# A transformer layer on eight cores: the adaLN weights read as every fourth row of four units

## The chip, the cores and the metric

The program runs on the 8 cores of one Trainium2 chip. The metric is device time of the slowest core in microseconds. Each core computes 64 of the 512 tokens and streams all the weights (280 MB) from its own copy in the chip's memory.

## The reference

One layer of a trunk: multi-head latent attention with a block-causal mask, then a squared-ReLU MLP. Both are sandwiched in RMSNorms and modulated by the conditioning vector c (adaLN). Model width D = 2048, hidden width 8192, all float32. What matters here:

```
c_act = silu(c)                                          # (1, 2048)
shift, scale, gate = split(c_act @ w_ada + b_ada, 3)     # w_ada (2048, 3 * 2048), one for each of 2 sub-layers
h = rmsnorm(x, g_pre) * (1 + scale) + shift
x = x + gate * rmsnorm(fn(h), g_post)                    # fn: attention, then relu(h @ w_up)**2 @ w_down
```

The product c_act @ w_ada is a sum over 2048 rows of w_ada, each times one silu factor. The order of the rows in this sum is free, if each row meets its own factor.

## The kernel before

**Units.** Every weight is cut on the host into units of 128 partitions x 2048 floats (1 MB, 8 KB a partition): 96 of w_ada ("ada"), 64 of w_up, 64 of w_dn, 16 of w_wo, some of the attention's. SyncE (SP) issues one transfer a unit, in the fixed list ORDER, into the ring `raw` of 14 buffers. `source(x)` (L233 to L238) says where a unit lies in memory. For ada, up and the others it is one contiguous megabyte. For "dn" it is every fourth row of a block of four units: partition p of unit i reads row 4p + i of the block's 512 rows of 8 KB, so the rows of one transfer lie 32 KB apart, and four transfers in a row cover the 4 MB.

**What holds SP back.** Before it issues unit u it waits until unit u - 14 has been read (`read`), and from the first w_uq on also until unit u - 3 has landed (`FLYING`, L344 to L348; the wait itself is in `filled`, L301). Up to the first w_uq up to a dozen transfers stand in the queue; from there three are in flight. The list holds 8, 8, 8 and 9 ada units, each followed by one w_cq and one w_ckv, then 5 ada units, then ada units that alternate with w_uq and w_uk, runs of 8, 5, 5 and 4 of them around w_uv, one for each two w_wo, two ahead of the MLP, 12 more inside its first steps and 4 at the very end. In the MLP four w_up and four w_dn units alternate; near the end eight w_up units follow one another, and then twelve w_dn units.

**adaLN.** An ada unit holds 2 x 128 rows of 1024 columns. Eight units (16 blocks of 128 rows, all 2048) make one set, whose column sums are eight columns of 128 outputs. VectorE (DVE) works through them: `ada(n)` (L656 to L681) multiplies each half of a unit by one silu factor per partition, `csil[:, 0, row]`, and adds it to `acc` (L675, L678). TensorE (PE) then sums over partitions (`col_sum`, L948), and DVE adds the bias (`columns`, L687). Two units of the first set, numbers 2 and 4, are summed by PE itself (`unit_sum`, L958). The last four units are multiplied by PE at the end (`late_gate`, L1264) with factors that `c_wide` (L900) holds spread. All of these take the factor of row 128 t + p from partition p, column t of `csil[:, 0, :]`.

**The start.** ScalarE (ACT) and DVE compute silu(c) (L401, L649 to L651), PE spreads two rows (L965, L967) and sums the squares of x (L970), DVE computes the rotary angles (`angles`, `reduced`, L702 to L716), and then ada units are worked through as they land.

Of the kernel before, what the change touches and what calls it, by code (L numbers as in the profile page):

```python
# [26 lines left out]
ALU = mybir.AluOpType  # L27
# [3 lines left out]
P = 128  # L31
CORES = 8
D = 2048
KT = D // P
TOK = 512
OWN = TOK // CORES
# [29 lines left out]
LATE = 4  # L66
# [82 lines left out]
def trunk(nc, xt, x_own, pos, mask, params, kv_gain, units, out):  # L149
    ctx = ExitStack()  # L150

    def sb(name, shape, dt=F32):
        return ctx.enter_context(nc.sbuf_tensor(name, shape, dt))

    def sem(name):
        return ctx.enter_context(nc.semaphore(name))
# [19 lines left out]
    wide = sb("wide", [P, 512])  # L176
    mask_u = sb("mask_u", [P, P], F32R)
    ident = sb("ident", [P, P])
# [5 lines left out]
    gain = sb("gain", [P, 2, KT])  # L184
    gcol = sb("gcol", [P, KT])
    csil = sb("csil", [P, 2, KT])
    stat = sb("stat", [P, 64])
    ps = ctx.enter_context(nc.psum_tensor("ps", [P, 8, 512], F32))

# [38 lines left out]
    c_wide = area[3][:, 1024:1024 + 2 * LATE * OWN].rearrange("p (r q) -> p r q", q=OWN)  # L228
# [4 lines left out]
    def source(x):  # L233

        kind, i = x
        if kind == "dn":
            return units[kind][4 * (i // 4):4 * (i // 4) + 4].rearrange("u p n -> (u p) n").rearrange("(p u) n -> u p n", u=4)[i % 4]
        return units[kind][i]  # L238

# [16 lines left out]
    def parts_of(x):  # L256

        slot = PART[x] % SPLIT
        return split[:, slot, 0, :], split[:, slot, 1, :]

    def tiled_by_four(v):

        return v.rearrange("p (m k) -> p k m", k=4)

    def tiled(v, n):
# [10 lines left out]
    consts, ones_done, dve_own = sem("consts"), sem("ones_done"), sem("dve_own")  # L276
    c_exp, ada_step, col_ps, col_done = sem("c_exp"), sem("ada_step"), sem("col_ps"), sem("col_done")
    c_done, pe_ada = sem("c_done"), sem("pe_ada")
    sq_done, sq_ps, rms_sd, rms_inv, xn_done = (sem(n) for n in ("sq_done", "sq_ps", "rms_sd", "rms_inv", "xn_done"))
    h_mod, h_used, ang_done, trig_done, mask_done = (sem(n) for n in ("h_mod", "h_used", "ang_done", "trig_done", "mask_done"))  # L280
    cq_sq, cq_sd, cq_inv, cq_out, cqt_ps, cq_done = (sem(n) for n in ("cq_sq", "cq_sd", "cq_inv", "cq_out", "cqt_ps", "cq_done"))
# [11 lines left out]
    up_out, ut_ps, relu_done, sqr_done, hid_hi, hid_lo = (sem(n) for n in (  # L293
        "up_out", "ut_ps", "relu_done", "sqr_done", "hid_hi", "hid_lo"))
    res_up, sq_fold, c_spread, late_ps = sem("res_up"), sem("sq_fold"), sem("c_spread"), sem("late_ps")
    out_done, out_put = sem("out_done"), sem("out_put")

    def filled(eng, x):
# [28 lines left out]
    def sum_bank(a):  # L327

        return 6 if a < 10 else free_bank(GATE2_SUMS + a - 10)
# [303 lines left out]
    def _(dve):  # L633
        own = [0]
        V = nc.vector

        def link(op_):
# [2 lines left out]
            op_.then_inc(dve_own, 1)  # L640
            dve.wait_ge(dve_own, own[0])

        V.memset(eps_col, EPS)
        V.memset(ones[:], 1.0).then_inc(ones_done, 1)
        dve.wait_ge(pos_full, 16)
# [3 lines left out]
        link(V.tensor_scalar(csil[:, 1, :], csil[:, 1, :], 1.0, None, ALU.add))  # L649
        link(V.reciprocal(csil[:, 0, :], csil[:, 1, :]))  # L650
        V.tensor_tensor(csil[:, 0, :], pcol[:, C_C:C_C + KT], csil[:, 0, :], ALU.mult).then_inc(c_done, 1)  # L651
        dve.wait_ge(c_done, 1)

        done = [0]

        def ada(n):  # L656

            for u in range(done[0], done[0] + n):
                if u in PE_ADA:
                    continue  # L660
                a, i = divmod(u, ACC_UNITS)
                src = filled(dve, ("ada", u)).rearrange("p (k n) -> p k n", k=2)
                for k in (0, 1):
                    row, to = 2 * i + k, acc[:, a % 2, :]
                    if row == 0 and a == ACCS - 1:
                        dve.wait_ge(col_ps, a - 1)
                        link(V.tensor_tensor(tiled(to, 8), ident[:].unsqueeze(1).broadcast_to([P, 8, P]),
                                             pcol[:, C_BIAS + 8 * a:C_BIAS + 8 * a + 8].unsqueeze(2).broadcast_to([P, 8, P]),
                                             ALU.mult))
                    if row == 0 and a < ACCS - 1:  # L670
                        if a == 1:
                            dve.wait_ge(sq_ps, KT)
                        if a >= 2:
                            dve.wait_ge(col_ps, a - 1)
                        op_ = V.tensor_scalar(to, src[:, k], csil[:, 0, 0:1], None, ALU.mult)  # L675
                    else:
                        dve.wait_ge(ada_step, 2 * ADA_BEFORE[u] + k)
                        op_ = V.scalar_tensor_tensor(out=to, in0=src[:, k], scalar=csil[:, 0, row:row + 1], in1=to,  # L678
                                                     op0=ALU.mult, op1=ALU.add)
                    op_.then_inc(ada_step, 1)  # L680
            done[0] += n  # L681
# [17 lines left out]
        def angles():  # L699

            dve.wait_ge(row_ps, 1)
            V.tensor_scalar(ang, ps[:, 0, :], pcol[:, C_FREQ:C_FREQ + 1], None, ALU.mult).then_inc(pos_used, 1)  # L702
            dve.wait_ge(pos_used, 1)

        def reduced():

            cos, sin = slice(0, 64), slice(64, 128)
            V.tensor_scalar(turns[sin], ang[sin], 1.0 / turn, None, ALU.mult)
            link(V.tensor_scalar(turns[cos], ang[cos], 1.0 / turn, 0.25, ALU.mult, ALU.add))
            link(V.tensor_scalar(turns, turns, magic, None, ALU.add))  # L710
            link(V.tensor_scalar(turns, turns, -magic, None, ALU.add))
            for n, c in enumerate((c1, c2, turn - c1 - c2)):
                link(V.scalar_tensor_tensor(out=angle, in0=turns, scalar=-c, in1=angle if n else ang,
                                            op0=ALU.mult, op1=ALU.add))
            link(V.tensor_scalar(angle[cos], angle[cos], 0.25 * turn, None, ALU.add))
            V.tensor_scalar(angle, angle, edge, -edge, ALU.min, ALU.max).then_inc(ang_done, 1)  # L716

        def normed(j):
# [2 lines left out]
            dve.wait_ge(own_ps, j + 1)  # L721
            V.tensor_tensor(four, four, wide[:].unsqueeze(1).broadcast_to([P, 4, TOK]), ALU.mult).then_inc(xn_done, 1)

        angles()
        reduced()
        ada(2)
        dve.wait_ge(rms_sd, 1)
        V.reciprocal(wide[:], wide[:]).then_inc(rms_inv, 1)
# [34 lines left out]
        for i in (4, 5):  # L763
# [6 lines left out]
            op_ = V.tensor_tensor(pair_sin[64:128, a], v[0:64], sin[64:128], ALU.mult)  # L770
# [3 lines left out]
        for r in range(4):  # L774
            rows, cols = slice(32 * r, 32 * r + 32), slice(OWN * (r % 2), OWN * (r % 2) + OWN)
# [46 lines left out]
        for q in range(1, 4):  # L822
# [4 lines left out]
                               in1=pcol[:, C_PRE + KT:C_PRE + KT + 8], op0=ALU.add, op1=ALU.mult)  # L827
# [13 lines left out]
        for n in range(4):  # L841
# [4 lines left out]
                               in1=pcol[:, C_PRE + KT + 8:C_PRE + 2 * KT], op0=ALU.add, op1=ALU.mult)  # L846
# [47 lines left out]
        for step in STEPS[1:]:  # L894
            kind, c = step
            if step == ("up", GATE2_ROWS):
                post = C_POST + KT
                V.tensor_copy(gcol[:, 8:16], pcol[:, post + 8:post + 16])
                link(V.tensor_tensor(gcol[:, 0:8], vec[:, GATE2:GATE2 + 8], pcol[:, post:post + 8], ALU.mult))
                V.tensor_copy(c_wide, csil[:, 0, KT - 2 * LATE:KT].unsqueeze(2).broadcast_to([P, 2 * LATE, OWN])).then_inc(c_spread, 1)  # L900
            if kind == "up" and 0 <= c - GATE2_ROWS < 4:
                diagonals(1, c - GATE2_ROWS)
            for i in range(4):
                x = (kind, 4 * c + i)
                if x == EDGE:
                    for n in range(4):
                        piece_lo_of(x, n)
                elif is_split(x):
                    lo(x)
                if i == 1 and step in PARTS_IN:  # L910
                    hidden_lo(PARTS_IN[step])
            if kind == "dn" and c + 1 == GATE2_SUMS:
                columns(10)
            ada(ada_after(*step))
# [24 lines left out]
    def _(pe):  # L939
        M = nc.tensor.matmul  # L940
# [11 lines left out]
        def unit_sum(u):  # L952

            src = filled(pe, ("ada", u)).rearrange("p (k n) -> p k n", k=2)
            for k in (0, 1):
                row = 2 * (u % ACC_UNITS) + k
                for i in range(8):
                    op_ = M(ps[:, sum_bank(0), i:i + 1], src[:, k, i * P:(i + 1) * P], csil[:, 0, row:row + 1],  # L958
                            start=u == PE_ADA[0] and row % 2 == 0 and i == 0, stop=False)
            op_.then_inc(pe_ada, 1)  # L960

# [3 lines left out]
        M(ps[:, 0, :], ones[0:1, :], pos_f, start=True, stop=True).then_inc(row_ps, 1)  # L965
        pe.wait_ge(kv_full, 16)
        M(ps[:, 1, :], ones[0:1, :], kv_row[0:1, :], start=True, stop=True).then_inc(row_ps, 1)  # L967
        for k in range(KT):
            pe.wait_ge(sq_done, k + 1)
            M(ps[:, 7, :], ones[:], sq_ring[:, k % 2, :], start=k == 0, stop=k == KT - 1).then_inc(sq_ps, 1)  # L970
# [3 lines left out]
        for k in range(KT):  # L974
            op_ = nc.tensor.transpose(ps[0:OWN, 2 + k // 4, k % 4 * P:(k % 4 + 1) * P], feat[:, k, 0:OWN], ident[:])
            if k % 4 == 3:
                op_.then_inc(own_ps, 1)
        pe.wait_ge(c_done, 1)
        for u in PE_ADA:
            unit_sum(u)  # L980
        pe.wait_ge(pos_used, 1)
# [2 lines left out]
        for j in range(4):  # L984
# [3 lines left out]
            for i in range(4):  # L988
                k = 4 * j + i
# [40 lines left out]
        for h in range(HEADS):  # L1030
            i, n = divmod(h, 4)
# [342 lines left out]
```

## Time and profile before

| | us |
|---|---|
| median of 3 runs (853.8 to 859.06) | 854.59 |
| the profiled execution | 859.03 |
| its span, slowest core (5) | 856.5 |
| its span, fastest core (6) | 842.2 |
| PE busy / DVE busy / ACT busy | 713.3 / 560.2 / 319.9 |
| moved from memory | 279.54 MB, 327 GB/s over the span |

The median is that of whole executions; the profile is one execution, whose slowest core's trace the page shows. "GB/s" in a stretch counts the packets that started in it; "DMA share" is the mean busy share of the core's 16 DMA engines. Matmuls of float32 leave two records for each instruction.

### The profile page before, as it was taken

What the parts mean: (1) busy time and instruction counts of PE and PEld (TensorE: products, weight loads), DVE (VectorE), ACT (ScalarE), POOL (GpSimd) and SP (SyncE); (2) the same over time, 40 slices, a digit from 0 to 9 for tenths busy, and PEclk for the clock granted to TensorE, in tenths of its full rate; (3) what the DMA queues carried; (4) which work ended last, traced back from release to release, by engine and by line L of the source; (5) the groups of instructions that cost most, each with busy time, mean ns of one, the idle gap of its engine ahead of it and who ended that gap; (6) DMA issues with size and microseconds to landing.
All of it is one profiled execution on the core that took longest, in us unless ns stands there. A gap on an engine that the chain in (4) does not pass through costs nothing.

```text
span 856.5 us, 7139 instructions; the slowest of 8 cores (842.2 to 856.5 us)
## 1 busy us (share of the span) xinstructions
PE 713.3 (83%) x2588; PEld 441.8 (52%) x2588; DVE 560.2 (65%) x471; ACT 319.9 (37%) x335; POOL 5.0 (1%) x18
## 2 busy tenths in 40 slices
PE   5977986988799999999587977677878787888887
PEld 2733333378657674533355655544556554555564
DVE  3766767666477583524678779776666776766675
ACT  2440011031211120000546544445556665555663
POOL 1000000000000000000000000000000000000000
PEclk9868888899997888787679889998999999999989
DMA  9999999999999999999999999999999999999997
GB/s 274 338 338 336 331 335 343 303 319 318 324 323 328 329 334 324 333 334 336 329 340 334 336 328 330 337 324 341 338 335 332 335 332 336 330 331 321 327 331 254
DMA packets 39256, 280.53 MB, mean 328 GB/s; under 512 B 4403, under 2 KB 4787, under 8 KB 5302
## 3 DMA queue, kind: packets, MB, share of 16 engines
q1 hardware_dynamic: 38832, 279.72, 98.5%
q8 instruction: 20, 0.33, 0.1%
q10 hardware_dynamic: 390, 0.36, 0.1%
q14 instruction: 14, 0.11, 0.1%
HBM read 279.54 MB, written 0.52 MB: 327 GB/s over the span
## 4 chain that ended last, share of the span: by engine, by line
DMA 55%; PE 32%; DVE 7%; ACT 3%; issue 2%; SPq 1%; ACTq 0%; DVEq 0%
DMA raw<-w_dn 18%; DMA raw<-w_up 18%; DMA raw<-w_ada 12%; PE ps L1114 8%; DMA raw<-w_ckv 4%; PE ps L1078 4%; PE ps L1055 4%; DVE split L858 3%; DVE acc L678 2%; PE ps L1091 2%; DMA raw<-w_uk 2%; PE ps L1167 2%; PE ps L996 2%; PE ps L970 2%; PE ps L1168 2%
## 5 line engine op out<-in xcount | busy, mean ns | idle before, releaser
L858 DVE TENSOR_TENSOR split<-raw,split 128x2048 fp32r<-128x2048 f32 x111 | 253.3, 2291 | 113.9 <-ACT split L541 113.8
L541 ACT ACTIVATE split<-raw 128x2048 fp32r<-128x2048 f32 x111 | 211.2, 1911 | 153.0 <-DMA raw<-w_up 78.1
L678 DVE SCALAR_TENSOR_TENSOR acc<-raw,csil,acc 128x1024 f32<-128x1024 f32 x169 | 216.9, 1283 | 56.5 <-DMA raw<-w_ada 50.1
L1167 PE MATMUL ps<-split,small 128*128 128x512 f32 x256 | 106.2, 415 | 34.5 <-DVE split L858 34.3
L1167 PE MATMUL ps<-split,h_parts 128*128 128x512 f32 x192 | 88.6, 461 | 52.2 <-DVE split L858 49.2
L1168 PE MATMUL ps<-split,small 128*128 128x512 f32 x256 | 101.6, 397 | 0.0
L1167 PEld LDWEIGHTS ps<-split,h_parts 128*128 128x128 f32 x192 | 41.4, 216 | 83.6 <-issue 42.0
L1168 PE MATMUL ps<-split,h_parts 128*128 128x512 f32 x192 | 83.4, 434 | 0.0
L1167 PEld LDWEIGHTS ps<-split,small 128*128 128x128 f32 x256 | 48.9, 191 | 59.7 <-issue 51.0
L1114 PE MATMUL ps<-raw,heads 128*64 128x512 f32 x128 | 68.7, 702 | 0.0
L996 PE MATMUL ps<-raw,feat 128*128 128x512 f32 x128 | 64.2, 647 | 0.0
L1185 PE MATMUL ps<-raw,feat 128*64 128x512 f32 x128 | 58.6, 600 | 0.0
L1168 PEld LDWEIGHTS ps<-split,small 128*128 128x128 f32 x256 | 48.9, 191 | 8.9 <-issue 0.2
L996 PEld LDWEIGHTS ps<-raw,feat 128*128 128x128 f32 x128 | 25.0, 206 | 42.1 <-issue 42.1
L1168 PEld LDWEIGHTS ps<-split,h_parts 128*128 128x128 f32 x192 | 41.5, 216 | 8.2
L429 ACT ACTIVATE feat<-feat,vec,gain 128x512 f32<-128x512 f32 x16 | 11.7, 802 | 86.7 <-DVE gain L690 86.7
L1114 PEld LDWEIGHTS ps<-raw,heads 128*64 128x64 f32 x128 | 20.1, 158 | 46.4 <-issue 46.4
L948 PE MATMUL ps<-ones,acc 128*128 128x1 f32 x176 | 26.0, 277 | 14.7 <-DVE acc L678 14.7
L948 PEld LDWEIGHTS ps<-ones,acc 128*128 128x128 f32 x176 | 25.8, 231 | 20.8 <-DVE acc L678 12.5
L687 DVE TENSOR_TENSOR vec<-ps,pcol 128x8 f32<-128x8 f32 x11 | 1.8, 163 | 51.5 <-PE ps L948 51.5
L1078 PE MATMUL ps<-work_p,latent 128*128 128x256 f32 x128 | 34.3, 436 | 0.0
L1185 PEld LDWEIGHTS ps<-raw,feat 128*64 128x64 f32 x128 | 16.3, 138 | 34.2 <-issue 34.2
(176 smaller groups left out, 629.9 us busy)
## 6 DMA issues: line engine op xcount, KB each, us to landing
raw<-w_ada SPq DMA_DIRECT2D x95, 1024.0 KB, 10.0
raw<-w_up SPq DMA_DIRECT2D x64, 1024.0 KB, 9.5
raw<-w_dn SPq DMA_DIRECT2D x64, 1024.0 KB, 9.3
raw<-w_wo SPq DMA_DIRECT2D x16, 1024.0 KB, 9.4
raw<-w_uq SPq DMA_DIRECT2D x6, 1024.0 KB, 9.8
feat<-xt SPq DMA_DIRECT2D x4, 1024.0 KB, 11.5
raw<-w_cq SPq DMA_DIRECT2D x4, 1024.0 KB, 34.2
raw<-w_ckv SPq DMA_DIRECT2D x4, 1024.0 KB, 34.0
```

Source lines behind the costliest of these rows:

```text
L541: A(parts_of(x)[0], src, ACT.Copy).then_inc(hi_done, 1)
L678: op_ = V.scalar_tensor_tensor(out=to, in0=src[:, k], scalar=csil[:, 0, row:row + 1], in1=to, op0=ALU.mult, op1=ALU.add)
L858: V.tensor_tensor(low, src, high.bitcast(F32), ALU.subtract).then_inc(lo_done, 1)
L948: op_ = M(ps[:, sum_bank(a), i:i + 1], acc[:, a % 2, i * P:(i + 1) * P], ones[:, 0:1], start=a > 0, stop=a > 0 or i == 7)
L970: M(ps[:, 7, :], ones[:], sq_ring[:, k % 2, :], start=k == 0, stop=k == KT - 1).then_inc(sq_ps, 1)
L996: op_ = M(ps[:, t, :], feat[:, k, t * P:(t + 1) * P], w_kv[:, i, :], start=first, stop=last)
L1055: M(o, qp[:, k, p * P:(p + 1) * P], ckv_t[:, k, :], start=k == 0, stop=False)
L1078: op_ = M(o, ckv[:, k, rc * P:(rc + 1) * P], p_t[:, k, 256 * g:256 * g + 256], start=k == 0, stop=k == TT - 1)
L1114: op_ = M(ps[0:OWN, n, :], qn[:, h, :], w[:, blocks[n]], start=h == 0, stop=h == HEADS - 1)
L1167: M(o, st, low[:, cols], start=first, stop=False)
L1168: return M(o, st, high[:, cols], start=False, stop=last)
L1185: op_ = M(ps[0:OWN, 2 + c % 2, :], h2_f[:, 4 * i + k, :], w[:, blocks[k]], start=False, stop=False)
```

## The change

`source` gives ada units the pattern that dn units have: unit i of a block of four is every fourth row of the 4 MB, at a pitch of 32 KB. What lands in partition p of unit i of a block is thus another row of w_ada, and needs another silu factor. The host's arrays stay as they are. A block of four units holds rows 1024 b to 1024 b + 1023 of a set (b = 0, 1); its row of 8 KB number r = 4p + j holds, for k = 0, 1, the matrix row 128 (2 (r div 128) + k) + r mod 128 of the block. So the new table `c_set[p, (b, j, k)]` takes its factor from partition (4p + j) mod 128 of `csil` and from column 8b + 2 (p div 32) + k.

It is built once. DVE writes four 0/1 matrices into the scratch tile `wide` (`selectors`: for each j every fourth column of the identity, four times side by side), PE multiplies each with `csil` into PSUM bank 6 (`every_fourth`), and DVE copies the right columns for each 32 partitions (`c_by_set`). All readers of the factors then read `c_set`.

```diff
+    c_set = sb("c_set", [P, KT])
...
     def source(x):
         kind, i = x
-        if kind == "dn":
+        if kind in ("dn", "ada"):
             return units[kind][4 * (i // 4):4 * (i // 4) + 4].rearrange("u p n -> (u p) n").rearrange("(p u) n -> u p n", u=4)[i % 4]
         return units[kind][i]
...
+    def every_fourth(j):
+        return wide[:, P * j:P * j + P]
...
+        def selectors():
+            to = wide[:].rearrange("p (j g m) -> p j g m", j=4, g=4)
+            src = ident[:].rearrange("p (m j) -> p j m", j=4)
+            for g in range(4):
+                V.tensor_copy(to[:, :, g], src).then_inc(select_done, 1)
...
-        dve.wait_ge(c_done, 1)
...
-                        op_ = V.tensor_scalar(to, src[:, k], csil[:, 0, 0:1], None, ALU.mult)
+                        op_ = V.tensor_scalar(to, src[:, k], c_set[:, 0:1], None, ALU.mult)
...
-                        op_ = V.scalar_tensor_tensor(out=to, in0=src[:, k], scalar=csil[:, 0, row:row + 1], in1=to,
+                        op_ = V.scalar_tensor_tensor(out=to, in0=src[:, k], scalar=c_set[:, row:row + 1], in1=to,
...
+        def c_by_set():
+            dve.wait_ge(c_turned, 1)
+            turned = ps[:, 6, 0:4 * KT].rearrange("p (j b x) -> p b j x", j=4, b=2)
+            to = c_set[:].rearrange("p (b j k) -> p b j k", b=2, j=4)
+            for g in range(4):
+                rows = slice(32 * g, 32 * g + 32)
+                V.tensor_copy(to[rows], turned[rows, :, :, 2 * g:2 * g + 2]).then_inc(c_set_done, 1)
+            dve.wait_ge(c_set_done, 4)
+
+        dve.wait_ge(consts, 13)
+        selectors()
         angles()
         reduced()
+        c_by_set()
         ada(2)
...
+        pe.wait_ge(select_done, 4)
+        pe.wait_ge(c_done, 1)
+        for j in range(4):
+            op_ = M(ps[:, 6, KT * j:KT * j + KT], every_fourth(j), csil[:, 0, :], start=True, stop=True)
+        op_.then_inc(c_turned, 1)
         for k in range(KT):
             pe.wait_ge(sq_done, k + 1)
...
-        pe.wait_ge(c_done, 1)
+        pe.wait_ge(c_set_done, 4)
         for u in PE_ADA:
             unit_sum(u)
```

`unit_sum` and `c_wide` change from `csil[:, 0, ...]` to `c_set[:, ...]` in the same way.

The order of DVE's instructions at the start, before (`work_q` holds the angles, `csil` the silu):

```order
L651 TENSOR_TENSOR csil<-pcol,csil 128x16
L702 TENSOR_SCALAR work_q<-ps,pcol 128x512
L708 TENSOR_SCALAR work_q<-work_q 64x512
L709 TENSOR_SCALAR work_q<-work_q 64x512
L710 TENSOR_SCALAR work_q<-work_q 128x512
L711 TENSOR_SCALAR work_q<-work_q 128x512
L713 SCALAR_TENSOR_TENSOR work_q<-work_q 128x512 x3
L715 TENSOR_SCALAR work_q<-work_q 64x512
L716 TENSOR_SCALAR work_q<-work_q 128x512
L675 TENSOR_SCALAR acc<-raw,csil 128x1024
```

and in the changed kernel (`c` is the tile `c_set`):

```order
L665 TENSOR_TENSOR csil<-pcol,csil 128x16
L655 COPY wide<-ident 128x4x32 x4
L714 TENSOR_SCALAR work_q<-ps,pcol 128x512
L720 TENSOR_SCALAR work_q<-work_q 64x512
L721 TENSOR_SCALAR work_q<-work_q 64x512
L722 TENSOR_SCALAR work_q<-work_q 128x512
L723 TENSOR_SCALAR work_q<-work_q 128x512
L725 SCALAR_TENSOR_TENSOR work_q<-work_q 128x512 x3
L727 TENSOR_SCALAR work_q<-work_q 64x512
L728 TENSOR_SCALAR work_q<-work_q 128x512
L743 COPY c<-ps 32x16 x4
L687 TENSOR_SCALAR acc<-raw,c 128x1024
```

Four copies come in behind the silu, and four small ones between the angles and the first ada step.

PE's first instructions, before (`acc` holds the squares of x, `ident` turns x, L958 is `unit_sum`, L948 `col_sum`):

```order
L965 MATMUL ps<-work_q,ones 128x512
L967 MATMUL ps<-work_q,ones 128x512
L970 MATMUL ps<-acc,ones 128x512 x16
L975 MATMUL ps<-ident,feat 64x128 x16
L958 MATMUL ps<-csil,raw 128x1 x32
L948 MATMUL ps<-ones,acc 128x1 x8
```

and in the changed kernel:

```order
L990 MATMUL ps<-work_q,ones 128x512
L992 MATMUL ps<-work_q,ones 128x512
L996 MATMUL ps<-csil,wide 128x16 x4
L1000 MATMUL ps<-acc,ones 128x512 x16
L1005 MATMUL ps<-ident,feat 64x128 x16
L983 MATMUL ps<-c,raw 128x1 x32
L973 MATMUL ps<-ones,acc 128x1 x8
```

Four products stand ahead of the sums of squares; nothing else moves.

## Rows read from the trace of the kernel before

**Rows 1.** The page of the slowest core: its head, bytes by slice, the chain by engine.
```profile
span 856.5 us, 7139 instructions; the slowest of 8 cores (842.2 to 856.5 us)
...
GB/s 274 338 338 336 331 335 343 303 319 318 324 323 328 329 334 324 333 334 336 329 340 334 336 328 330 337 324 341 338 335 332 335 332 336 330 331 321 327 331 254
...
DMA 55%; PE 32%; DVE 7%; ACT 3%; issue 2%; SPq 1%; ACTq 0%; DVEq 0%
```

**Rows 2.** DMA issues: destination<-source, engine, count, KB each, median us to landing.
```profile
raw<-w_ada SPq DMA_DIRECT2D x95, 1024.0 KB, 10.0
raw<-w_up SPq DMA_DIRECT2D x64, 1024.0 KB, 9.5
raw<-w_dn SPq DMA_DIRECT2D x64, 1024.0 KB, 9.3
```

**Rows 3.** SP's own waits: who waited for what: us in total, times, longest.
```profile
SPq L301 <- DMA raw<-w_ada: 175.2, 58, 19.6
```

**Rows 4.** Stretches of core 0: busy us of five engines, PEclk, DMA share, GB/s.
```profile
165.00:391.00 226.00, 199.69 (x937) 130.42 (x936) 129.19 (x152) 37.99 (x87) 0.00 (x0) 0.96 1.00 329
400.00:830.00 430.00, 329.00 (x1172) 216.63 (x1171) 303.76 (x195) 235.85 (x177) 0.00 (x0) 0.94 1.00 333
```

**Rows 5.** The same view, core 5.
```profile
165.00:391.00 226.00, 214.50 (x905) 140.92 (x905) 124.28 (x145) 38.21 (x87) 0.00 (x0) 0.85 1.00 325
400.00:830.00 430.00, 338.97 (x1196) 222.19 (x1195) 308.00 (x204) 235.95 (x184) 0.00 (x0) 0.93 1.00 333
```

**Rows 6.** The same view, core 7.
```profile
165.00:391.00 226.00, 204.72 (x948) 132.25 (x947) 132.45 (x155) 38.04 (x87) 0.00 (x0) 0.96 1.00 335
400.00:830.00 430.00, 332.59 (x1184) 220.70 (x1184) 305.53 (x194) 235.60 (x175) 0.00 (x0) 0.93 1.00 335
```

**Rows 7.** Four short stretches of core 0, same columns.
```profile
114.00:140.00 26.00, 24.16 (x48) 8.64 (x48) 19.03 (x15) 2.65 (x4) 0.00 (x0) 0.88 1.00 338
227.00:249.00 22.00, 22.00 (x95) 13.45 (x95) 13.53 (x20) 5.53 (x11) 0.00 (x0) 1.00 1.00 337
774.00:785.00 11.00, 8.98 (x37) 7.19 (x38) 7.82 (x6) 6.46 (x6) 0.00 (x0) 1.00 0.99 323
800.00:822.00 22.00, 19.95 (x82) 13.96 (x81) 17.68 (x12) 15.25 (x13) 0.00 (x0) 1.00 1.00 340
```

**Rows 8.** The same four stretches of core 7.
```profile
114.00:140.00 26.00, 24.55 (x59) 10.20 (x60) 18.35 (x16) 2.93 (x4) 0.00 (x0) 0.87 1.00 335
227.00:249.00 22.00, 22.00 (x86) 13.84 (x86) 13.38 (x19) 4.97 (x10) 0.00 (x0) 0.92 1.00 337
774.00:785.00 11.00, 8.99 (x30) 4.79 (x30) 5.94 (x6) 5.39 (x5) 0.00 (x0) 1.00 0.98 337
800.00:822.00 22.00, 17.65 (x74) 12.80 (x73) 17.64 (x12) 15.28 (x13) 0.00 (x0) 1.00 1.01 337
```

**Rows 9.** Timeline of DVE at the start: start us, us, line, operation, count, [idle before].
```profile
8.48 0.17 DVE L651 TENSOR_TENSOR csil<-pcol,csil 128x16 f32<-128x16 f32 x1
10.26 0.75 DVE L702 TENSOR_SCALAR work_q<-ps,pcol 128x512 f32<-128x512 f32 x1 [1.60 <-PE ps L965]
...
15.49 0.43 DVE L716 TENSOR_SCALAR work_q<-work_q 128x512 f32<-128x512 f32 x1
22.06 0.75 DVE L675 TENSOR_SCALAR acc<-raw,csil 128x1024 f32<-128x1024 f32 x1 [6.14 <-DMA raw<-w_ada]
```

**Rows 10.** Timeline of PE at the start, same columns.
```profile
9.94 1.91 PE L967 MATMUL ps<-work_q,ones 1*128 1x512 f32 x2
13.05 17.60 PE L970 MATMUL ps<-acc,ones 128*128 128x512 f32 x32 [1.21 <-ACT acc L410]
```

**Rows 11.** Timeline of POOL: the last of its constants.
```profile
4.61 0.19 POOL L385 MEMSET mask_u<- 1x128 f32 x1
```

**Rows 12.** Groups by line: count | busy us, mean ns of one | idle before.
```profile
L958 PE MATMUL ps<-csil,raw 128*128 128x1 f32 x64 | 10.6, 302 | 0.0
```

More of the change, by code:

```diff
@@ L278, in trunk @@
     c_done, pe_ada = sem("c_done"), sem("pe_ada")
+    c_turned, c_set_done = sem("c_turned"), sem("c_set_done")
     sq_done, sq_ps, rms_sd, rms_inv, xn_done = (sem(n) for n in ("sq_done", "sq_ps", "rms_sd", "rms_inv", "xn_done"))
@@ L295, in trunk @@
     res_up, sq_fold, c_spread, late_ps = sem("res_up"), sem("sq_fold"), sem("c_spread"), sem("late_ps")
+    select_done = sem("select_done")
     out_done, out_put = sem("out_done"), sem("out_put")
@@ L899, in _ @@
                 link(V.tensor_tensor(gcol[:, 0:8], vec[:, GATE2:GATE2 + 8], pcol[:, post:post + 8], ALU.mult))
-                V.tensor_copy(c_wide, csil[:, 0, KT - 2 * LATE:KT].unsqueeze(2).broadcast_to([P, 2 * LATE, OWN])).then_inc(c_spread, 1)
+                V.tensor_copy(c_wide, c_set[:, KT - 2 * LATE:KT].unsqueeze(2).broadcast_to([P, 2 * LATE, OWN])).then_inc(c_spread, 1)
             if kind == "up" and 0 <= c - GATE2_ROWS < 4:
@@ L957, in unit_sum @@
                 for i in range(8):
-                    op_ = M(ps[:, sum_bank(0), i:i + 1], src[:, k, i * P:(i + 1) * P], csil[:, 0, row:row + 1],
+                    op_ = M(ps[:, sum_bank(0), i:i + 1], src[:, k, i * P:(i + 1) * P], c_set[:, row:row + 1],
                             start=u == PE_ADA[0] and row % 2 == 0 and i == 0, stop=False)
```

## The prediction, as put on record before the changed kernel ran

> **What bounds the kernel now.** I read the page first, then the DMA issues, then SP's own waits, then the stretches of all eight cores, and last the start of DVE's and PE's timelines. The page's row of bytes by slice never falls to idle: 274 GB/s in the first slice, 254 in the last, and between 303 and 343 in the other 38 [rows 1]. In the long stretches the DMA share reads 1.00, and the cores' rates there lie between 325 and 335 GB/s [rows 4 to 6]. The chain of waits gives DMA 55% and PE 32% [rows 1], but PE's part only means that some waits were traced through PE: the transfers went on under them at the same rate. So the stream of 1 MB units (266 of them in `raw` and the four of `xt`) sets the time, and a unit that takes one per cent less or more of the stream moves the end by as much. SP waits 58 times for the third ada unit back, 175.2 us in all [rows 3]: that is the rule of three transfers in flight, not a lack of buffers.
>
> **The stream's price, kind by kind.** The change swaps the address pattern of the 96 ada units, 96 x 1.049 MB = 101 MB of the 280. The trace of before has both patterns: w_up, w_ada and the rest are read from contiguous megabytes, w_dn already in rows of 8 KB at 32 KB. Four short stretches lie inside runs of one kind on every core: 114:140 and 227:249 inside nine ada units in a row, 774:785 inside the last eight w_up, 800:822 inside the last twelve w_dn. Means over the eight cores (core 0 first and core 7 last are shown, [rows 7, 8]):
> - ada, with a dozen transfers queued (114:140): 338.4 GB/s, core 0 338 and core 7 335. 1.0486 MB / 338.4 = 3.099 us a unit.
> - ada, three in flight (227:249): 330.9, 337 and 337: 3.169 us.
> - w_up, contiguous, three in flight (774:785): 329.3, 323 and 337: 3.184 us.
> - w_dn, at a pitch, three in flight (800:822): 335.1, 340 and 337: 3.129 us.
>
> So the pitched kind is the quicker of the last two by 0.055 us a unit (1.7%). Its median from issue to landing says the same, 9.3 against 9.5 us with three in flight [rows 2]; the 10.0 of ada holds the long queue at the start and can't be compared. Core 7 shows no difference at all between w_up and w_dn (337, 337), so the effect is small and not on every core.
>
> **Term 1, the 58 ada units with three in flight** (96 less the 38 that are issued before the first w_uq). Each goes from 3.169 to the pitched 3.129: 58 x 0.040 = 2.3 us less. Bounds: 0, if core 7's equality is the rule; 58 x 0.055 = 3.2 us less; and the other way the page's slices of 318 to 319 GB/s [rows 1], the lowest that last for more than one slice, 3.297 us: 58 x 0.128 = 7.4 us more.
>
> **Term 2, the 38 ada units of the deep queue.** No pitched unit runs with a dozen queued, so this price is bounded. With the long queue contiguous units do better than with three in flight (3.099 against 3.169), so there is less to win: the upper gain is 38 x 0.055 = 2.1 us, nothing is the middle, pitched units that keep 3.129 cost 38 x 0.030 = 1.1 us, and at 318 GB/s 38 x 0.198 = 7.5 us more. I take nothing: the two neighbours lie on either side of it.
>
> **Term 3, what is added at the start.** DVE: four copies (`selectors`, 128x4x32 of `ident` into `wide`) behind the silu. They need POOL's thirteenth constant, which is there at 4.80 us [rows 11]; DVE ends L651 at 8.65 and then waits for PE until 10.26 [rows 9]. A 128x16 operation takes 0.17 us there and a 128x512 one 0.43 [rows 9]: four cost 0.7 to 1.7 us against 1.6 us of idle time. Behind `reduced` come four copies of 32x16 (`c_by_set`), 0.17 us each, 0.7 us after 15.92, and a wait for PE's four products. Then DVE stood idle for 6.14 us until ada unit 0 landed at 22.06 [rows 9]. The cover is that idle time; without it 1 to 2 us would go to each ada step behind. Queued behind the new wait are only ada(2) and the norm of x, and nobody waits for these before 22 us.
> PE: four products of 128x16 after L967. The nearest row is L958, a 128x1 product: 10.6 us of busy time for 64 records, two to an instruction, so 0.33 us an instruction and 1.3 us for four [rows 12]. L967 ends at 11.85 and L970 begins at 13.05, after 1.21 us of waiting for ACT [rows 10]. So the sums of squares start 0.1 to 0.6 us late. They pass it on to `wide`, to DVE's norm and to the first column sum, and then to SP's release of a buffer; there the queue of a dozen units (about 40 us) stands between this and an empty stream. I cost it at nothing, at most 0.6 us. `unit_sum` and `ada` read other columns of another small tile of the same shape: nothing. The removed wait of DVE for c_done, nothing. SP issues the same number of transfers in the same order, 128 rows of 8 KB each as before; the last unit, in two halves, has rows of 4 KB at 32 KB instead of at 8 KB: two transfers, nothing.
>
> **Sum.** -2.3 + 0 + 0 = -2.3 us. The profiled execution took 859.03 us (span 856.5 and 2.5 around it), which gives 856.7; it was the slowest of the three. Against the median of 854.59 the sum is 852.3; I say **852.5**. About 1%, 8.5 us, is what can be told from no change.
>
> **A rule against it.** The last row of [rows 7] shows pitched rows of w_dn at 340 GB/s. The Trainium skill (DMA: Bandwidth & Descriptors, Latency and other measured facts) says that row pitches of large powers of two slow a copy, with 207 GB/s at 512 KiB, and advises a padded pitch or contiguous tiles. At 207 GB/s a unit would take 5.07 us and this kernel an estimated 96 x 1.9 = 185 us more. By that rule the trace disagrees for 32 KB, the pitch used here; I give the figure no weight, only the direction.
>
> **The rivals.**
> - *The pitch lifts whatever shares the memory with it, faster.* For it: with none pitched, the stretch 165:391 runs at 331.4 GB/s as a mean of eight cores (329 on core 0, 335 on core 7), and 400:830, where 64 of about 142 units are pitched, at 334.0 (333, 335) [rows 4, 6]; on the slowest core 325 against 333 [rows 5]. If pitch alone does this, a stream that is all pitched gains 1.75% by the means and 5.5% by core 5. Ada units are 58% of the units in 165:391, 75% of the first 165 us and 11% of the rest. By the means: 2.3 + 2.2 + 0.9 = 5.4 us, 849; by core 5: 7.2 + 6.8 + 2.8 = 16.8 us, 838. I name 844, the middle, over 1% faster. Against it: the two stages differ in more than the pattern, core 7 shows nothing, and 114:140 reached 338.4 with nothing pitched.
> - *Pitched rows collide when many are in flight, slower.* Place: the 38 ada units before the first w_uq, and the mixed stretch behind, where ada alternates with contiguous kinds. Price: 318 GB/s for all ada units, 7.5 + 7.4 = 14.9 us, 869.5. It decides from the point where ada units run below 325 GB/s on average (8.5 us / 96 = 0.089 us over some 3.14). For it: each row of a unit then starts 32 KB behind the last instead of 8, and no row shows the deep queue with such addresses. Against it: w_dn holds 335 through twelve units in a row.
> - *The order of rows does nothing*, as the byte count and packet size stay: 854.5.
>
> **Chances.** Forecast 0.58, the lift 0.22, collisions 0.14, nothing 0.06. From them: faster by over 1% 0.23 (the lift, less its weak half, and a little of the forecast's own spread), within 1% 0.62, slower by over 1% 0.15. The range takes in the lift's middle, and of the collisions the deep queue alone (854.6 + 7.5): **843 to 863**.
>
> **What the new profile would show.** Right: w_ada's stretches with three in flight at about 335 GB/s, 114:140 still at 335 to 340, w_ada's median landing after the start down to 9.3, DVE's first ada step still at about 22 us behind some 4 us of idle time, L970's successor at most 0.6 us later, and the same stretches of w_up and w_dn unchanged. The lift: 165:391 at 336 or more on core 5 also between ada units. Collisions: 114:140 below 325. The forecast is wrong if the slices at the start move by more than 2%, if the w_up stretch moves too, or if DVE's ada steps begin later than 23 us.

## The result

Over 22 executions each, the changed kernel takes 852.51 us (850.17 to 855.43) and the kernel before 854.57 us (852.63 to 859.06): 2.06 us less. The ratio of the runs is 0.9973, 95% interval 0.9963 to 0.9983, so 1.5 to 3.2 us less. That is a quarter of one per cent: clear of no difference at all, but within the 1% that the prediction called no change. In a few executions on the chips of the experiments below the cores of one die show a granted clock of 0.78 to 0.85 and the time is 3 to 7 us longer; they are counted in the medians and ratios, three in e2 and two in e9, whose ratios they raise.

The page of the changed kernel: head, GB/s in 40 slices of the span, the chain of waits by engine.

```profile
span 848.4 us, 7164 instructions; the slowest of 8 cores (840.9 to 848.4 us)
...
GB/s 264 335 346 339 319 341 338 338 328 332 336 338 332 338 338 326 336 329 333 335 336 338 333 333 341 335 339 333 328 335 338 329 330 336 328 332 336 336 341 249
...
DMA 79%; PE 13%; DVE 5%; ACT 1%; issue 1%; SPq 0%; ACTq 0%; DVEq 0%
```

The slices between the first and the last now lie between 319 and 346, and the hollow of 303 to 319 in slices 8 to 10 of [rows 1] is gone. The page of before shows core 5 and this one core 2, each the slowest of its execution. The chain gives DMA 79% instead of 55%; that is how the waits happened to be traced back, since the transfers ran through in both.

Before the stretches are compared, a warning stands on the two profiled executions. The one of before took 859.03 us, as long as the longest of its 22 (859.06); the one of after took 850.17, the shortest of its 22. They lie 8.9 us apart, and the two kernels 2.1. Three quarters of what the two traces show between them is the difference of two executions, not of two kernels.

The four short stretches of core 0, which answer to [rows 7] (busy us of PE, PEld, DVE, ACT and POOL, PEclk, DMA share, GB/s):

```profile
114.00:140.00 26.00, 24.55 (x54) 9.86 (x55) 19.98 (x17) 2.93 (x4) 0.00 (x0) 0.87 1.00 339
227.00:249.00 22.00, 22.00 (x82) 12.39 (x81) 15.03 (x23) 5.86 (x12) 0.00 (x0) 0.96 1.01 341
774.00:785.00 11.00, 9.18 (x30) 5.06 (x31) 6.80 (x6) 6.22 (x4) 0.00 (x0) 1.00 0.98 337
800.00:822.00 22.00, 16.67 (x70) 12.07 (x69) 17.06 (x10) 14.03 (x10) 0.00 (x0) 1.00 1.00 335
```

and of core 7, which answer to [rows 8]:

```profile
114.00:140.00 26.00, 23.78 (x48) 8.49 (x48) 21.26 (x18) 2.94 (x4) 0.00 (x0) 0.91 1.01 340
227.00:249.00 22.00, 22.00 (x80) 12.63 (x80) 14.44 (x23) 5.84 (x12) 0.00 (x0) 0.94 1.01 335
774.00:785.00 11.00, 9.51 (x32) 4.93 (x30) 6.42 (x5) 5.14 (x5) 0.00 (x0) 1.00 1.01 325
800.00:822.00 22.00, 18.44 (x78) 13.54 (x76) 17.32 (x12) 14.25 (x11) 0.00 (x0) 1.00 1.00 340
```

Means over the eight cores, before and after: 338.4 and 341.0 GB/s (114:140, ada, long queue), 330.9 and 339.1 (227:249, ada, three in flight), 329.3 and 332.8 (774:785, w_up, whose pattern is as it was), 335.1 and 337.5 (800:822, w_dn, likewise). (Transfers issued just before a stretch still land in it, so 227:249 also holds the end of one w_uk unit.) The ada stretch with three in flight rose most, by 2.5%; but both kinds that the change doesn't touch rose too, by 1.1% and 0.7%, as is to be expected between two such executions.

The slowest core of before, core 5, answers to [rows 5] with

```profile
165.00:391.00 226.00, 216.04 (x915) 143.40 (x913) 122.00 (x143) 38.32 (x87) 0.00 (x0) 0.84 1.00 334
400.00:830.00 430.00, 342.88 (x1229) 227.14 (x1228) 314.67 (x208) 243.41 (x190) 0.00 (x0) 0.94 1.00 337
```

334 and 337 instead of 325 and 333. The median time from issue to landing of w_ada in 165:391, where three are in flight, is 9.5 us before (core 5):

```profile
raw<-w_ada SPq DMA_DIRECT2D x41, 1024.0 KB, 9.5
```

and after (core 2):

```profile
raw<-w_ada SPq DMA_DIRECT2D x41, 1024.0 KB, 9.3
```

That is the fall that was forecast, but kinds that the change doesn't touch fell too: over the whole execution w_up from 9.5 to 9.4 us and w_dn from 9.3 to 9.2.

The start of DVE's timeline (start us, us, line, operation, count, [idle before]), which answers to [rows 9]:

```profile
9.21 0.41 DVE L660 CAST work_q<-work_q 1x512 f32<-1x512 int32 x1 [8.18 <-DMA work_q<-pos]
...
10.51 0.81 DVE L655 COPY wide<-ident 128x128 f32<-128x128 f32 x4
11.85 0.75 DVE L714 TENSOR_SCALAR work_q<-ps,pcol 128x512 f32<-128x512 f32 x1 [0.53 <-PE ps L990]
...
17.43 0.77 DVE L743 COPY c<-ps 32x16 f32<-32x16 f32 x4
22.10 0.75 DVE L687 TENSOR_SCALAR acc<-raw,c 128x1024 f32<-128x1024 f32 x1 [3.91 <-DMA raw<-w_ada]
```

and of PE's, which answers to [rows 10]:

```profile
11.61 1.91 PE L992 MATMUL ps<-work_q,ones 1*128 1x512 f32 x2
13.45 1.89 PE L996 MATMUL ps<-csil,wide 128*128 128x16 f32 x8
15.18 16.91 PE L1000 MATMUL ps<-acc,ones 128*128 128x512 f32 x32
```

The position row landed 1.67 us later in this execution (DVE's first cast at 9.21 instead of 7.54), and everything at the start is shifted by that. From there, the four copies take 0.81 us, and DVE's wait for PE shrinks from 1.60 to 0.53; the four small copies take 0.77; the first ada step begins at 22.10 us, at 22.06 before, behind 3.91 us of idle time where there were 6.14. The four products take 1.89 us (0.33 an instruction had been read from L958, it is 0.47), and L1000 begins 1.66 us after L992 ends, where 1.20 us had passed before: 0.46 us late.

### The profile page after: what moved, and what is told of

Its sections match the earlier page's. It is cut to its first block, busy times and chain, and to the rows that moved or that the text cites. A ratio compares the mean times of both kernels' runs of the same rounds, so it can differ in the third digit from the quotient of the medians.

```text
span 848.4 us, 7164 instructions; the slowest of 8 cores (840.9 to 848.4 us)
## 1 busy us (share of the span) xinstructions
PE 693.4 (82%) x2596; PEld 432.3 (51%) x2596; DVE 561.9 (66%) x479; ACT 320.3 (38%) x335; POOL 5.0 (1%) x18
## 4 chain that ended last, share of the span: by engine, by line
DMA 79%; PE 13%; DVE 5%; ACT 1%; issue 1%; SPq 0%; ACTq 0%; DVEq 0%
DMA raw<-w_ada 26%; DMA raw<-w_up 22%; DMA raw<-w_dn 22%; DVE acc L690 3%; PE ps L1144 3%; DMA raw<-w_wo 2%; DMA raw<-w_uk 2%; DMA raw<-w_uq 2%; PE ps L1000 2%; PE ps L1026 2%; PE ps L983 1%; DMA raw<-w_uv 1%; DMA work_q<-pos 1%; ACT split L548 1%; PE ps L1085 1%
## 5 line engine op out<-in xcount | busy, mean ns | idle before, releaser
L690 DVE SCALAR_TENSOR_TENSOR acc<-raw,c,acc 128x1024 f32<-128x1024 f32 x169 | 216.9, 1283 | 67.5 <-DMA raw<-w_ada 61.6
L1197 PE MATMUL ps<-split,h_parts 128*128 128x512 f32 x192 | 89.4, 466 | 57.0 <-DVE split L883 54.0
L1198 PE MATMUL ps<-split,h_parts 128*128 128x512 f32 x192 | 84.5, 440 | 0.0
L1026 PE MATMUL ps<-raw,feat 128*128 128x512 f32 x128 | 65.9, 662 | 0.0
L1144 PE MATMUL ps<-raw,heads 128*64 128x512 f32 x128 | 58.2, 611 | 0.0
L1144 PEld LDWEIGHTS ps<-raw,heads 128*64 128x64 f32 x128 | 17.9, 141 | 38.9 <-issue 38.9
L973 PE MATMUL ps<-ones,acc 128*128 128x1 f32 x176 | 24.0, 266 | 12.6 <-DVE acc L690 12.6
L973 PEld LDWEIGHTS ps<-ones,acc 128*128 128x128 f32 x176 | 23.6, 215 | 18.5 <-DVE acc L690 11.7
L1226 PEld LDWEIGHTS ps<-two_eye,feat 128*128 128x128 f32 x128 | 31.1, 324 | 2.5 <-ACT feat L582 1.1
L1226 PE MATMUL ps<-two_eye,feat 128*128 128x64 f32 x128 | 30.1, 378 | 0.7 <-ACT feat L582 0.7
```

The costliest lines, as they stand in the source:

```text
L973: op_ = M(ps[:, sum_bank(a), i:i + 1], acc[:, a % 2, i * P:(i + 1) * P], ones[:, 0:1], start=a > 0, stop=a > 0 or i == 7)
L1026: op_ = M(ps[:, t, :], feat[:, k, t * P:(t + 1) * P], w_kv[:, i, :], start=first, stop=last)
L1144: op_ = M(ps[0:OWN, n, :], qn[:, h, :], w[:, blocks[n]], start=h == 0, stop=h == HEADS - 1)
L1197: M(o, st, low[:, cols], start=first, stop=False)
L1198: return M(o, st, high[:, cols], start=False, stop=last)
L1226: op_ = M(ps[:, c % 2, k * OWN:(k + 1) * OWN], tiled_by_four(up_rows[:, c % 2, :])[:, k, :], two_eye[:], start=True, stop=True)
```

## The experiments

Twelve runs in three groups, on three chips. Those chips are quicker: the kernel before takes 842.39, 841.99 and 842.38 us on them, against 854.57 on the chip of the result. Each ratio is against the runs of before on the same chip; it is not the quotient of the medians, and can differ from it by 0.1% (e2: 1.0011 against 1.0002). Each run has 11 or 12 executions, e8 only 5.

All variants but the changed kernel itself use one trick: the host stores a kind so that reading "row p of block, then every b-th" delivers what a contiguous unit delivered. The engines' work then stays exactly that of before (in e2 and e10 that of the changed kernel), and only addresses differ.

```diff
+BLOCK = {'dn': 4, 'ada': 4}
     def source(x):
         kind, i = x
-        if kind == "dn":
-            return units[kind][4 * (i // 4):4 * (i // 4) + 4].rearrange("u p n -> (u p) n").rearrange("(p u) n -> u p n", u=4)[i % 4]
+        b = BLOCK.get(kind, 1)
+        if b > 1:
+            return units[kind][b * (i // b):b * (i // b) + b].rearrange("u p n -> (u p) n").rearrange("(p u) n -> u p n", u=b)[i % b]
         return units[kind][i]
```

| | pitched units | this, us | before, us | ratio, 95% interval |
|---|---|---|---|---|
| e3 nothing pitched | 0 | 843.36 | 842.39 | 1.0005, 0.9989 to 1.0021 |
| e11 the same | 0 | 843.25 | 842.38 | 1.0000, 0.9984 to 1.0017 |
| e2 work alone | 64 | 842.53 | 842.39 | 1.0011, 0.9993 to 1.0028 |
| e10 the same | 64 | 842.24 | 842.38 | 0.9992, 0.9977 to 1.0006 |
| e1 ada pattern alone | 160 | 841.13 | 842.39 | 0.9989, 0.9980 to 0.9999 |
| e6 the same | 160 | 841.38 | 841.99 | 0.9996, 0.9987 to 1.0005 |
| e5 the change | 160 | 841.28 | 841.99 | 0.9994, 0.9986 to 1.0003 |
| e9 the same | 160 | 841.37 | 842.38 | 0.9993, 0.9973 to 1.0013 |
| e4 all kinds in fours | 252 | 840.25 | 842.39 | 0.9982, 0.9974 to 0.9991 |
| e12 the same | 252 | 840.75 | 842.38 | 0.9976, 0.9962 to 0.9990 |
| e7 w_ada, w_dn at 256 KB | 160 | 843.71 | 841.99 | 1.0014, 1.0003 to 1.0025 |
| e8 all kinds at 12 KB | none at a power of two | 847.49 | 841.99 | 1.0064, 1.0051 to 1.0078 |

**The pattern of the ada units alone** (e1: the diff above on the kernel before; no `c_set`, no selectors).

> The kernel before, with only the address pattern of the 96 ada units changed: the host stores w_ada so that a read of every fourth row of four units delivers what a contiguous unit delivered. No table c_set, no selectors, no four products. Theory A (the pattern gives the whole gain, the added work is hidden): 2 us less than before, 852.5, ratio 0.9975, the same as the change. Theory B (the pattern gives more, and the work at the start takes some of it back): 3 to 4 us less, ratio 0.9955 to 0.996. Theory C (the gain does not come from the pattern at all but from the start's new timing): no difference, 854.6.

1.26 us less, with no change to the start. Theory C, no difference, is left out by the interval's upper end of 0.9999, that is, only just. The size is some 0.6 of what A gave; the chip is another.

**The added work alone** (e2).

```diff
 # the changed kernel, with
+BLOCK = {'dn': 4}
+        # host: the rows of w_ada stored unit by unit in the order that c_set wants
```

> The changed kernel with its table c_set, selectors and four products, but every ada unit read as one contiguous megabyte (the host stores it in the order that the table wants). Theory A: as before, 854.6, ratio 1.000, at most 0.6 us more. Theory B: 1 to 2 us more, ratio 1.001 to 1.002. Theory C: 2 us less.

0.14 us more by the medians; the interval holds A and B, and not theory C's 2 us less.

**Nothing pitched** (e3: `BLOCK = {}`).

> The kernel before with the 64 w_dn units also read as contiguous megabytes, so that nothing is pitched (the host stores the rows in the order that the kernel wants). Theory A (a pitched unit saves some 0.02 to 0.04 us, whatever its kind): 64 of them are worth 1.3 to 2.6 us, so 856 to 857, ratio 1.0015 to 1.003. The lift (a stage with pitched units runs faster as a whole): 4 to 8 us more, ratio 1.005 to 1.01. If only w_ada's stretches profit: no difference.

0.97 us more by the medians, less than the 1.3 to 2.6 of A; the interval holds no difference as well. A stage-wide lift of 4 to 8 us is excluded.

**All kinds that come in fours** (e4: w_ada, w_ckv, w_cq, w_uk, w_uv, w_wo, w_up, w_dn with 4).

> Every kind but w_uq and w_rope (which aren't in fours) is stored so that it is read as every fourth row of four units: 252 of the 266 units of the ring instead of 64. No added work on the engines. Theory A (each pitched unit saves 0.02 to 0.04 us): 188 more units, 4 to 7.5 us less, 847 to 850.5, ratio 0.991 to 0.995. Saturation (what pitch gives, ada and dn have already given): 852.5 as the change. Collisions (when all in flight are pitched, w_cq and w_ckv far from their block's others): slower than the change, 853 to 858.

2.14 us less, against 1.26 for the ada units alone. No collision, and less than the 4 to 7.5 us of A, which the interval excludes. Saturation, no gain beyond that of e1, stays open, since the intervals of e1 and e4 overlap. The clearest contrast is with e3, whose engines do the same work with nothing pitched: 3.11 us by the medians, and ten of the twelve executions of e4 are quicker than the quickest of e3.

Second group, on another chip. **The change itself** (e5) and **the pattern alone** (e6), side by side:

> The changed kernel itself, once more. Kernel before and e1 to e4 ran at 842.39 us and below on a quicker chip, where the pattern of the ada units alone gave 0.9989 [0.998, 0.9999]. If the size of the gain belongs to the chip: 0.9985 to 0.999 where before takes some 842 us, 0.997 to 0.9975 where it takes some 855. If the table's work hides something (or costs), it differs from the next run by more than the interval.

> The pattern of the 96 ada units alone, once more, beside the changed kernel on the same chip. Theory A (the work at the start is hidden): equal to e5 within 0.1%. Theory B (the work costs 1 to 2 us): 0.1 to 0.2% less than e5.

841.28 and 841.38 us: 0.1 us apart, as it should be if the pattern is the whole of the change and the table's work costs and gives nothing that shows. But here neither can be told from the kernel before: both intervals hold no gain, and both sizes are smaller than on the chip of the result.

**256 KB between rows** (e7: `BLOCK = {'dn': 32, 'ada': 32}`).

> w_ada and w_dn in blocks of 32 units instead of four: the rows of a transfer are still 8 KB, but 256 KB apart. No added work. Theory A (distance between rows spreads the reads, more is no worse): as the pattern at 32 KB or 1 to 2 us less. Collisions at large powers of two: 160 units slow down; if to some 207 GB/s, 5.07 us instead of 3.13 each, 310 us more; if the rate falls by a tenth, 50 us more. Where the pattern has no say: as before.

1.7 us more than before and 2.3 more than the same units at 32 KB. So more distance is not better: 256 KB costs 0.2% against before, and not a tenth or more. Whether it costs that as a power of two or as a distance is not shown, since no pitch near it that is no power of two was run.

**Padded rows** (e8: nothing in blocks; each row of 8 KB followed by 4 KB that isn't read).

```diff
+PAD = {kind: 1024 for kind in ("ada", "ckv", "cq", "uq", "uk", "uv", "wo", "up", "dn")}
-    units = {kind: inp(f"w_{kind}", (n, P, 1024 if kind == "rope" else UNIT)) for kind, n in KINDS.items()}
+    units = {kind: inp(f"w_{kind}", (n, P, 1024 if kind == "rope" else UNIT + PAD.get(kind, 0))) for kind, n in KINDS.items()}
```

> Every kind is stored with 4 KB of unused bytes behind each row of 8 KB, and read as a unit whose rows lie 12 KB apart (no row pitch is a power of two; w_rope stays). No added work. If powers of two in the pitch cost something, at 8 as at 32 KB: 3 to 10 us less than before, ratio 0.988 to 0.997. If the gain of 32 KB comes from the distance between the rows: a part of it, ratio 0.998 to 1.000. If contiguous reads have an advantage of their own (w_up against w_dn shows none): slower than before.

5.5 us more, the largest effect of all, over five executions (845.73 to 848.77). Of the three cases it is the last one, slower than before; the first, 3 to 10 us less, is excluded. In this run w_dn has also lost its 32 KB, worth some 0.9 us on the other two chips; the rest belongs to the 12 KB, and why they cost it is not shown. Its two long stretches on core 0 (same columns as above),

```profile
165.00:391.00 226.00, 205.33 (x963) 133.00 (x961) 133.01 (x157) 41.57 (x96) 0.00 (x0) 0.97 1.00 337
400.00:830.00 430.00, 334.95 (x1192) 222.05 (x1190) 305.19 (x188) 234.70 (x171) 0.00 (x0) 0.94 0.99 336
```

beside those of the changed kernel on the same chip (e5),

```profile
165.00:391.00 226.00, 205.00 (x957) 132.72 (x955) 133.91 (x157) 41.40 (x96) 0.00 (x0) 0.95 1.00 339
400.00:830.00 430.00, 341.67 (x1258) 226.02 (x1257) 308.99 (x194) 237.94 (x178) 1.28 (x1) 0.94 1.00 338
```

and of 256 KB (e7):

```profile
165.00:391.00 226.00, 206.71 (x952) 133.70 (x951) 133.26 (x156) 40.11 (x94) 0.00 (x0) 0.96 1.00 336
400.00:830.00 430.00, 336.82 (x1214) 223.73 (x1216) 307.96 (x192) 236.37 (x175) 0.61 (x1) 0.94 1.00 338
```

The padded kernel is 2 GB/s below in both stretches on this core. Over the eight cores it reads 337.3 and 336.1 where e5 reads 338.3 and 338.6, so its loss sits mostly in the MLP. 256 KB reads 336.6 and 337.9, some 1.1 and 0.9 us of time in the two stretches; that doesn't place its loss, as the changed kernel itself read 338.3 here and 337.4 on the third chip in 165:391.

Third group, on a third chip: the four that matter, again.

> The changed kernel a third time. It gave 0.9973 where the kernel before takes 854.57 us, and 0.9994 [0.9986, 1.0003] on a chip where it takes 841.99. If the size depends on the chip's own rate: 0.997 to 0.998 should before take 850 us or more, 0.999 to 1.000 should it take some 842. If instead all three are samples of one effect: 0.998 to 0.9995 whatever before takes.

> The table's work alone, all ada units contiguous, a second time (0.9993 to 1.0028 the first). If it is hidden by DVE's idle time at the start: 1.000, the interval below 1.001. If it costs what 4 copies, 4 products and 4 copies take in a row: 1.001 to 1.003.

> Nothing pitched, a second time (1.0005 [0.9989, 1.0021] the first). If a pitched unit saves 0.01 to 0.02 us: 0.6 to 1.3 us more than before, 1.001 to 1.0015. If the rate of the chip sets the size: 1.001 at 842 us of before, 1.002 to 1.003 at 855 us.

> 252 of the 266 units pitched, a second time (0.9982 [0.9974, 0.9991] the first). If each pitched unit saves some 0.01 us: 0.998, and 0.001 below the changed kernel beside it. If the chip's rate sets the size: 0.995 to 0.996 where before takes 855 us.

The medians repeat the first group to within 0.5 us and in the same order: 843.25, 842.24, 841.37, 840.75. The changed kernel's interval is too wide to choose between a gain that belongs to the chip and one effect seen four times. The work alone gave 0.14 us more the first time and 0.14 less now, with the interval's upper end at 1.0006, below the 1.001 of work that isn't hidden. With nothing pitched the interval again holds no difference. With 252 units pitched the gain is there a second time, and all eleven executions are quicker than ten of the eleven with nothing pitched. The DVE timeline of the work alone (e10) shows the cover still in place, the small copies and then 4.17 us of idle time before the first ada step:

```profile
16.48 0.77 DVE L745 COPY c<-ps 32x16 f32<-32x16 f32 x4
21.41 0.75 DVE L689 TENSOR_SCALAR acc<-raw,c 128x1024 f32<-128x1024 f32 x1 [4.17 <-DMA raw<-w_ada]
```

Core 0 in the long stretches, with nothing pitched (e11),

```profile
165.00:391.00 226.00, 203.01 (x947) 130.06 (x945) 132.73 (x155) 39.95 (x93) 0.00 (x0) 0.96 1.00 337
400.00:830.00 430.00, 342.04 (x1233) 228.36 (x1233) 309.13 (x193) 237.58 (x178) 1.28 (x1) 0.93 1.00 338
```

with w_dn and w_ada pitched (e9),

```profile
165.00:391.00 226.00, 204.85 (x947) 131.70 (x945) 132.66 (x156) 40.09 (x93) 0.00 (x0) 0.96 1.00 338
400.00:830.00 430.00, 340.48 (x1242) 226.74 (x1244) 309.48 (x194) 237.64 (x179) 1.28 (x1) 0.94 1.00 339
```

and with 252 units pitched (e12):

```profile
165.00:391.00 226.00, 206.48 (x950) 135.05 (x950) 133.30 (x156) 40.77 (x95) 0.00 (x0) 0.95 1.00 337
400.00:830.00 430.00, 338.19 (x1240) 224.43 (x1241) 308.83 (x194) 237.61 (x178) 1.28 (x1) 0.95 1.00 338
```

400:830 goes from 338 to 339 and back to 338, 165:391 from 337 to 338 to 337: one trace of a core cannot carry a difference of 0.1 to 0.3%. The executions can, barely.

The means over eight cores, one execution each (e1 to e4 on the first chip, e9 to e12 on the third), don't place the gain either:

| GB/s | pitched | 114:140 | 227:249 | 800:822 | 165:391 | 400:830 |
|---|---|---|---|---|---|---|
| e3 | nothing | 340.0 | 339.9 | 334.0 | 337.4 | 338.1 |
| e2 | w_dn | 344.4 | 340.5 | 339.3 | 337.9 | 338.9 |
| e1 | w_dn, w_ada | 340.4 | 341.0 | 340.3 | 338.3 | 338.8 |
| e4 | 252 units | 341.0 | 343.6 | 333.8 | 338.4 | 338.3 |
| e11 | nothing | 345.5 | 340.4 | 335.4 | 337.5 | 337.8 |
| e10 | w_dn | 345.1 | 342.1 | 335.5 | 338.1 | 338.5 |
| e9 | w_dn, w_ada | 343.8 | 339.3 | 339.5 | 337.4 | 338.6 |
| e12 | 252 units | 344.0 | 342.0 | 337.5 | 337.9 | 338.4 |

From w_dn alone to w_dn and w_ada, which is what the change does, 227:249 moves by +0.5 on the first chip and -2.8 on the third, and 114:140 falls on both. So the 2.5% by which the ada stretch rose on the chip of the result is not repeated. What does repeat is small: with w_dn pitched (e2, e10) 400:830 reads 0.75 GB/s more than with nothing pitched, on both chips, but with w_up pitched too (e4, e12) it is back by 0.1 to 0.6.

Taken together, on these three chips: 64 pitched w_dn units are worth 0.97 and 0.87 us, 0.014 us a unit; the 96 ada units 1.26, 0.61, 0.71 and 1.01 us (with the work or without), a mean of 0.9, 0.009 a unit; 188 units beyond w_dn 2.14 and 1.63 us, 0.010 a unit. Single intervals mostly reach 1.0. The case rests on the order of 0, 160 and 252 pitched units, kept in every group that has them, and on the gap between its ends, 3.11 and 2.50 us. e4 and e12 are the quickest version: clearly quicker than before (0.9982 and 0.9976), and 0.6 us quicker than the change beside it (840.75 and 841.37), which the intervals don't separate.

## Why the prediction was right or wrong

**The stream bounds the kernel: right.** Changes of addresses alone moved the time with every engine's work as it was: 252 units at 32 KB against none are 3.11 and 2.50 us quicker, and the layout that only lowered the rate (e8) is 5.5 us slower than before. The rates in the long stretches of before lie between 325 and 337 GB/s over all eight cores, a little wider than the 325 to 335 of the prediction.

**The sum, -2.3 us and 852.5 us: met, -2.06 us and 852.51.** It doesn't follow that its terms were right. The sum gave 852.3, rounded to 852.5 without a reason; that the median falls within 0.01 us of that is luck, with an interval of 1.5 to 3.2 us on the difference.

**Term 1, 0.040 us a unit: not confirmed, and too large on three chips.** If only the 58 units gained, the result is 2.06 / 58 = 0.036 us a unit on its own chip, close to the term; on the other three it is 0.61 to 1.26 us, 0.011 to 0.022 a unit, and the traces of the first and third show no rise in 227:249 that repeats. Here lies the step that fails: the price was read as a difference between stretches of 22 and 22 us (and 11 us for w_up) in one execution, the longest of 22. The rows of after show how far such a stretch moves by itself: w_up's rate rose by 1.1% between the two traces with nothing changed for it, and the term stood on 1.3%. On the chip of the result the change gives 2.06 / 96 = 0.021 us a unit if spread over all ada units; removed from w_dn on the other chips it is 0.014, where the rows had said 0.055 between w_up and w_dn. The direction was right, and in size core 7's equality in [rows 8] was the better guide.

**Term 2, the deep queue's 38 units at nothing: open.** 114:140 rose from 338.4 to 341.0, just above the 335 to 340 that the prediction asked for, and less than the 227:249 stretch; but the executions differ by more, and on the first and third of the other chips it is lower with w_ada pitched (340.4 and 343.8) than without (344.4 and 345.1). No run pitched only those 38. If they gain as the others do, the right sum came from 96 units at about half the price instead of 58 at the whole.

**Term 3, the start: right, one size off.** 0.7 to 1.7 us were given for the first copies and 0.7 for the last, they take 0.81 and 0.77; the sums of squares start 0.46 us late (0.1 to 0.6); the first ada step is at 22.10 us. The products take 1.89 us and not 1.3: a 128x1 product was too small a model for 16 columns. It cost nothing that shows, since the cover was there: e5 and e6 differ by 0.1 us, e2 and e10 average 1.000.

**What would show it wrong, came.** The prediction named a rise of the w_up stretch as a sign against it, and it rose, by 1.1%. It named slices at the start that move by more than 2%, and they did: the first went from 274 to 264, the fifth from 331 to 319, the eighth from 303 to 338. Both signs were badly chosen, since they don't separate another kernel from another execution; the experiments had to do that.

**The lift: excluded at its stated size.** 165:391 stands at 334 GB/s on core 5 and not at 336 or more, and from nothing to 252 pitched units (e3 and e4, e11 and e12) the time falls by 3.11 and 2.50 us, where the lift had 5.4 to 16.8 for the 96 ada units alone.

**Collisions at 32 KB: excluded.** The 114:140 stretch is at 341 GB/s, not below 325, and 252 pitched units are no slower.

**Within 1%: right.** On the three quicker chips every layout but the padded one lies within 3.5 us (840.25 to 843.71), where the range allowed 20. The chance of 0.23 for over 1% faster doesn't come out of its own words: the lift's 0.22 less its weak half and a little more is nearer 0.15.

That rows 32 KB apart make the stream quicker is shown by 252 units against none, on two chips. That the change's own gain is this, and not the new work, is supported but near the noise: the work alone gives nothing twice, the pattern alone 1.26 us (interval just clear of no gain) and 0.61 us (not clear). For the 2.06 us on the chip of the result it is argued from there, since no run was made on it with the pattern alone.

What stays open is why the same change is worth 2.1 us there and 0.6 to 1.3 on three others. A part may be scatter: the ratio's interval of 0.9963 to 0.9983 overlaps with those of e1 and e9 and only just misses those of e5 and e6. The chip of the result also reads slower, the changed kernel at 336.0 GB/s in 400:830 as a mean of eight cores where e5 and e9 read 338.6. A slower chip may have more to win, but this is a guess.

## What to carry to other kernels

Where a stream of large transfers bounds a kernel and its DMA share is already 1.00, as here, the order of rows in memory was worth 0.2% to 0.4% at its best and cost 0.7% at its worst; if it is tried, have the host store the new order and no engine has to turn anything. Before two traces are compared stretch by stretch, set each profiled execution beside the median of its kernel: a stretch whose work didn't change is the yardstick. A price read from one short stretch of one execution is known no better than that yardstick moves.

## What the runs showed of the hardware

Rows of 8 KB, 1 MB a transfer, all eight cores streaming, on the same chip: 32 KB apart in 160 to 252 of the 266 units is 0.2% to 0.4% quicker than all contiguous (843.36 against 841.13 and 840.25 us, 843.25 against 841.37 and 840.75), 256 KB apart in 160 units costs 0.3% against 32 KB (843.71 and 841.38 us), and rows 12 KB apart cost 0.7% (847.49 and 841.38). I had expected the padded layout to be equal or better. The Trainium skill (DMA: Bandwidth & Descriptors, Latency and other measured facts) has it for copies within the chip's memory that large powers of two as a row pitch slow them, with 207 GB/s at 512 KiB, and that padding a pitch of 4 MiB by 4 KiB brings the rate back. At 256 KB a small loss of that sign is seen here, 0.3% against 32 KB. No run shows the page's own cases: a pitch of 512 KB wasn't run, and what e8 padded were rows that lie one behind another. The prediction's word that the trace disagrees with the page at 32 KB goes too far for the same reason.

The chip matters more than the change: the same kernel takes 854.57 us where the result was measured and 842 on the three chips of the experiments, 1.5%. The DMA share in the long stretches is 1.00 in the changed kernel's traces from either side (after, e5, e9).
